# One of three conv projections moved from 96-matmul chunks to seven-product steps, and a new order of attention work per head

### Which function is being tuned?

```python
def sb_attend(q, k, v, q_pos, k_pos):
    z = jnp.einsum('bqhd,bkhd->bhqk', q, k).astype(jnp.float32) * SB_SCALE
    visible = (k_pos[None, :] < q_pos[:, None])[None, None]
    log_1m_beta = jnp.where(visible, jax.nn.log_sigmoid(-z), 0.0)
    after = lax.cumsum(log_1m_beta, axis=3, reverse=True) - log_1m_beta
    w = jnp.where(visible, jnp.exp(jax.nn.log_sigmoid(z) + after), 0.0)
    return jnp.einsum('bhqk,bkhd->bqhd', w.astype(v.dtype), v)

def layer(h, attend, conv_state, w_in, w_out, ...):
    xn = rms_norm(h, g_pre_mix)
    proj = jnp.einsum('btd,de->bte', xn, w_in)
    q, k, v, gate_b, gate_c, conv_in = jnp.split(proj, SPLITS, axis=-1)
    attn = attend(q, k, v).reshape(b, t, ATTN_WIDTH)
    conv_y, conv_last = short_conv(gate_c * conv_in, conv_state, conv_w)
    mix = jnp.concatenate([group_rms_norm(attn, g_attn_out, HEAD_DIM),
                           group_rms_norm(gate_b * conv_y, g_conv_out, CONV_GROUP)], axis=-1)
    h = h + rms_norm(jnp.einsum('bte,ed->btd', mix, w_out), g_post_mix)
    ...
```

### Which lines change?

The gate_c projection leaves the units. It is made as four further seven-product steps (SEVEN_STEPS is 16 and IN_STEPS is 14, where IN_STEPS was 10), stored to the DRAM scratch, loaded back per group by `load_c` and multiplied by rstd twice by `scale_c`. A unit then has two chunks with eight points in place of three with twelve. The pieces stand at new points: the norm sums of the head before move from point 12 of its own unit to point 3 of the next, the transposes of v, of the ends and of k to 4, 5 and 6 (k directly ahead of the exponents, which stay at point 6), the conv norm from 8 to 7, attention's weights times values from 9 to 8, behind the transposes of the next head's cached keys, which use bank a. ScalarE and VectorE have their work in a matching new order. Behind the last unit, MIX_ORDER and the places of the last norms change: the last head's norm sums at step 6 and the last group's at step 13 of the loop, which was step 7.

```diff
     SLOTS = 4
-    PAIR_T = 12
+    PAIR_T = 8
     FRONT = 4
     FRONT_T = 2 * FRONT
     IN_T = FRONT_T + PAIR_T * GROUPS // 2
     QKV_STEPS = 3 * HEADS // 2
-    IN_STEPS = QKV_STEPS - FRONT // 2
+    SEVEN_STEPS = QKV_STEPS + GROUPS // 2
+    IN_STEPS = SEVEN_STEPS - FRONT // 2
     OUT_T = 4 * KC + 6
...
                   for part in ("hi", "lo")]
-        qkv_scr = nc.dram_tensor("qkv_scr", (P, QKV_STEPS, 2, T), F32, kind="Internal").ap()
+        qkv_scr = nc.dram_tensor("qkv_scr", (P, SEVEN_STEPS, 2, T), F32, kind="Internal").ap()
         sp_hi, sp_lo = (ff[:, :, :].rearrange("p f t -> p (f t)")[:, 0:ZW] for ff in (ff_hi, ff_lo))
...
             return 3 * j + {B21: 1, T1: 2, T4: 3}[q]
-        MIX_ORDER = list(range(7)) + [8, 9, 10, 7] + list(range(11, KC))
+        MIX_ORDER = list(range(7)) + list(range(8, KC - 1)) + [7, KC - 1]
+
+        def kc_bank(i):
+            return bank_a if i else bank_d
         def mix_rounded(c):
...
                 for k in range(PAIR_T):
-                    u, c, half = k // 6, k % 6 // 2, k % 2
-                    at_col = 3 * AW + c * GROUPS * P + (2 * p + u) * P
+                    u, c, half = k // 4, k % 4 // 2, k % 2
+                    at_col = 3 * AW + 2 * c * GROUPS * P + (2 * p + u) * P
                     load(phase, k, w_in_v[:, TK * half:TK * (half + 1), at_col:at_col + P])
...
                 half, n = {IN_B11: (0, 0), IN_B12: (0, 1), IN_B21: (1, 0), IN_B22: (1, 1)}[b]
-                at_col = HEAD_COLS[s % 3] + (2 * (s // 3) + n) * P
+                if s < QKV_STEPS:
+                    at_col = HEAD_COLS[s % 3] + (2 * (s // 3) + n) * P
+                else:
+                    at_col = 3 * AW + GROUPS * P + (2 * (s - QKV_STEPS) + n) * P
                 sp.dma_start(in_raw[:, b, :].rearrange("p (k n) -> p k n", k=TK),
...
                     pe.wait_ge(o_copied, a)
-                    pe.wait_ge(norm_log, 2 * a - 1)
                 into(bank_a, kT[:, 0:P], qT[:, NMETA:TP], start=True)
...
                 for j in range(2):
-                    mm = turn(bank_d[:, j * P:(j + 1) * P], kc_tok[:, j, :], P)
+                    mm = turn(kc_bank(i)[:, j * P:(j + 1) * P], kc_tok[:, j, :], P)
                 mm.then_inc(kc_turned, 1)
...
             def unit(p, u, i):
-                conv_before, att = 2 * i - 1, 2 * i
-
-                def begin_keys():
+                att_before, conv_before = 2 * i - 2, 2 * i - 1
+
+                def att_norm():
+                    pe.wait_ge(abs_ready, i + 1)
+                    norm_sums(att_before, o_copied, i)
+
+                def keys_and_exponents():
                     turn_main(kT, k_turned, (ends_copied, i + 1), (ends_copied, i + 1))
+                    exponents(i)
                 def conv_norm():
                     pe.wait_ge(w_made, i + 1)
                     norm_sums(conv_before, k_copied, i + 1)
+                def cache_and_attend():
+                    if i + 1 < HEADS:
+                        turn_cache(i + 1, w_made, i + 1)
+                    attend(i, (norm_log, conv_before + 1) if i else (k_copied, 1))
+
                 at_point = {
                     1: lambda: scores(i),
-                    3: lambda: turn_main(vT, v_turned, (qkv_scaled, i + 1), (norm_log, att - 1) if i else (kc_copied, 1)),
-                    4: lambda: turn_ends(i),
-                    5: begin_keys,
-                    6: lambda: exponents(i),
-                    9: lambda: attend(i, (norm_log, conv_before + 1) if i else (k_copied, 1)),
+                    4: lambda: turn_main(vT, v_turned, (qkv_scaled, i + 1), (norm_log, att_before + 1) if i else (kc_copied, 1)),
+                    5: lambda: turn_ends(i),
+                    6: keys_and_exponents,
+                    8: cache_and_attend,
                 }
                 if i:
-                    at_point[8] = lambda: conv_norm()
-                if i + 1 < HEADS:
-                    at_point[11] = lambda: turn_cache(i + 1, o_copied, i + 1)
-                at_point[12] = lambda: norm_sums(att, *((kc_copied, i + 2) if i + 1 < HEADS else (o_copied, i + 1)))
-                for c in range(3):
+                    at_point[3] = att_norm
+                    at_point[7] = conv_norm
+                for c in range(2):
                     points = [at_point.get(4 * c + m, lambda: None) for m in range(1, 5)]
-                    chunk((PAIR_T, p, FRONT_T), 6 * u + 2 * c, FRONT + 3 * i + c, points, c == 0)
+                    chunk((PAIR_T, p, FRONT_T), 4 * u + 2 * c, FRONT + 2 * i + c, points, c == 0)
             turn_cache(0, cols_ready, 1)
...
                     out_part(e, c // TK, [c % TK])
-                if at == 7:
+                if at == 6:
+                    norm_sums(HEADS + GROUPS - 2, o_copied, HEADS)
+                if at == 13:
                     last_norm_and_rows()
...
                 act.dma_start(qkv, qkv_scr[:, 3 * (i // 2):3 * (i // 2) + 3, i % 2, :]).then_inc(qkv_loaded, 16)
+            def load_c(i):
+                if i:
+                    act.wait_ge(chunk_copied, FRONT + 2 * i)
+                act.dma_start(cT, qkv_scr[:, QKV_STEPS + i // 2, i % 2, :]).then_inc(c_loaded, 16)
+
             def store_head(prompt, sample, i, src, done):
...
             load_cache(vc_v, 0, vc, vc_loaded)
+            load_c(0)
             for k in range(2):
                 round_weights((PAIR_T, 0, FRONT_T), k)
             in_finish(IN_STEPS - 1)
             round_weights((PAIR_T, 0, FRONT_T), 2)
             for j in range(2):
-                act.wait_ge(in_stored[j], 16 * QKV_STEPS // 2)
+                act.wait_ge(in_stored[j], 16 * SEVEN_STEPS // 2)
             def unit(p, u, i):
-                conv_before, att = 2 * i - 1, 2 * i
-                for s in range(6):
-                    if s == 0 and i:
-                        norm_factor(att - 2)
-                    if s == 1:
-                        soft_finish(i)
-                    round_weights((PAIR_T, p, FRONT_T), 6 * u + s + LEAD)
-                    if s == 0:
-                        soft_begin(i)
-                        act.wait_ge(kc_turned, i + 1)
-                        if i + 1 < HEADS:
-                            load_cache(kc_v, i + 1, kc_tok, kc_loaded)
-                    if s == 1:
-                        softplus_high(i)
-                    if s == 2:
-                        if i:
-                            square_mix(y_conv[:, :], conv_before, (conv_step, 4 * i))
-                        act.wait_ge(k_copied, i + 1)
-                        act.wait_ge(ends_copied, i + 1)
-                        store_head(kp, ks, i, ktok, k_stored)
-                        store_head(vp, vs, i, vtok, v_stored)
-                        if i + 1 < HEADS:
-                            act.wait_ge(k_turned, i + 1)
-                            load_qkv(i + 1)
-                    if s == 3:
-                        weights_of(i)
-                        if i:
-                            norm_factor(conv_before)
-                    if s == 5:
-                        square_mix(buf_g[:, LATE], att, (o_copied, i + 1))
-                        if i + 1 < HEADS:
-                            act.wait_ge(o_ready, i + 1)
-                            load_cache(vc_v, i + 1, vc, vc_loaded)
+                att_before, conv_before = 2 * i - 2, 2 * i - 1
+
+                def tile(s):
+                    round_weights((PAIR_T, p, FRONT_T), 4 * u + s + LEAD)
+
+                if i:
+                    square_mix(buf_g[:, LATE], att_before, (o_copied, i))
+                    load_cache(vc_v, i, vc, vc_loaded)
+                    load_c(i)
+                tile(0)
+                soft_begin(i)
+                act.wait_ge(kc_turned, i + 1)
+                if i + 1 < HEADS:
+                    load_cache(kc_v, i + 1, kc_tok, kc_loaded)
+                soft_finish(i)
+                if i:
+                    norm_factor(att_before)
+                softplus_high(i)
+                tile(1)
+                tile(2)
+                if i:
+                    square_mix(y_conv[:, :], conv_before, (conv_step, 4 * i))
+                act.wait_ge(v_copied, i + 1)
+                act.wait_ge(ends_copied, i + 1)
+                store_head(vp, vs, i, vtok, v_stored)
+                tile(3)
+                act.wait_ge(k_copied, i + 1)
+                store_head(kp, ks, i, ktok, k_stored)
+                if i + 1 < HEADS:
+                    act.wait_ge(k_turned, i + 1)
+                    load_qkv(i + 1)
+                weights_of(i)
+                if i:
+                    norm_factor(conv_before)
             for i in range(HEADS):
...
                     .then_inc(mix_hi, 1)
-            for c in MIX_ORDER[:TK - 1]:
+            for c in MIX_ORDER[:10]:
                 mix_high(c)
+            square_mix(buf_g[:, LATE], end - 2, (o_copied, HEADS))
+            for c in MIX_ORDER[10:KC - 2]:
+                mix_high(c)
```

(113 more changed lines are left out.)

### What does the profiler show before the change?

The page is one execution under the profiler, slowest core; times in us unless marked ns, Lnnn a source line. Parts: engine busy times, 40 slices in busy tenths (PEclk is TensorE's granted clock), DMA queues, the critical chain, the costliest instruction groups (busy, mean ns, idle before and its releaser), DMA issues.

```text
span 2357.8 us, 42411 instructions
## 1 busy us (share of the span) xinstructions
PE 2330.6 (99%) x18072; PEld 2293.8 (97%) x18072; DVE 1693.4 (72%) x1957; ACT 1097.2 (47%) x1391; POOL 80.8 (3%) x154
## 2 busy tenths in 40 slices
PE   8999999999999999999999999999999999999999
PEld 7999999999998999999999999999999999999998
DVE  7866544544446578877777777777777788888887
ACT  4444445555555455444444444444444433333346
POOL 0000000000012110000000000000000000000012
PEclk9999999999999999999999999999999999999999
DMA  8454443233326775244443544435444785653562
GB/s 247 139 161 145 120 119 95 87 118 95 92 76 197 207 214 172 87 159 141 152 145 127 170 141 141 157 123 174 141 130 159 264 286 175 228 200 112 181 211 90
DMA packets 373455, 364.13 MB, mean 154 GB/s; under 512 B 9900, under 2 KB 324676, under 8 KB 372756
## 3 DMA queue, kind: packets, MB, share of 16 engines
q1 hardware_dynamic: 337648, 293.53, 40.3%
q10 hardware_dynamic: 35620, 67.89, 7.9%
HBM read 293.50 MB, written 67.88 MB: 153 GB/s over the span
## 4 chain that ended last, share of the span: by engine, by line
PE 91%; DVE 4%; DMA 2%; ACT 1%; issue 1%; SPq 0%; POOL 0%; ACTq 0%; DVEq 0%
PE ps L1274 37%; PE ps L1338 18%; PE ps L581 12%; PE ps L1097 8%; PE ps L1157 7%; PE ps L960 4%; PE ps L1221 2%; PE ps L904 2%; DMA ff_lo_scr<-hid_lo 1%; DMA w_raw<-in_w_out_dram 1%; DVE w_lo L567 1%; DVE in_s L2079 0%; DVE in_s_raw L2090 0%; ACT w_hi L561 0%; PE ps L1231 0%
## 5 line engine op out<-in xcount | busy, mean ns | idle before, releaser
L1274 PE MATMUL ps<-xs,t_hi 128*128 128x272 f32 x4672 | 885.3, 289 | 3.5 <-ACT m L1772 3.5
L1274 PEld LDWEIGHTS ps<-xs,t_hi 128*128 128x128 f32 x4672 | 735.5, 189 | 3.7 <-issue 3.7
L1274 PE MATMUL ps<-xs,t_lo 128*128 128x272 f32 x2336 | 676.7, 290 | 0.0
L2314 DVE TENSOR_TENSOR t_lo<-panel,t_hi 128x1024 fp32r<-128x1024 f32 (+1 forms) x396 | 474.5, 1199 | 212.5 <-ACT t_hi L1737 209.4
L1737 ACT CAST t_hi<-panel 128x1024 fp32r<-128x1024 f32 (+1 forms) x396 | 403.6, 1020 | 429.5 <-PE ps L1338 228.1
L1338 PE MATMUL ps<-xd,t_hi 128*128 128x272 f32 x2464 | 466.8, 289 | 3.3 <-DVE y_left L2494 1.1
L1274 PEld LDWEIGHTS ps<-xs,t_lo 128*128 128x128 f32 x2336 | 440.1, 188 | 0.0
L1338 PEld LDWEIGHTS ps<-xd,t_hi 128*128 128x128 f32 x2464 | 386.9, 188 | 4.6 <-issue 4.6
L1338 PE MATMUL ps<-xd,t_lo 128*128 128x272 f32 x1232 | 355.6, 289 | 0.0
L1338 PEld LDWEIGHTS ps<-xd,t_lo 128*128 128x128 f32 x1232 | 231.7, 188 | 0.0
L567 DVE TENSOR_TENSOR w_lo<-w_raw,w_hi 128x1024 fp32r<-128x1024 f32 x86 | 104.7, 1219 | 138.7 <-ACT w_hi L561 138.7
(11 more groups left out here) (262 smaller groups left out, 3346.4 us busy)
## 6 DMA issues: line engine op xcount, KB each, us to landing
panel<-in_w_gate_dram SPq DMA_DIRECT2D x43, 1024.0 KB, 5.1
panel<-in_w_up_dram SPq DMA_DIRECT2D x42, 1024.0 KB, 7.1
panel<-in_w_down_dram SPq DMA_DIRECT2D x32, 1024.0 KB, 7.3
in_raw<-in_w_in_dram SPq DMA_DIRECT2D x48, 512.0 KB, 4.4
w_raw<-in_w_in_dram SPq DMA_DIRECT2D x48, 512.0 KB, 4.0
ff_hi_scr<-hid_hi SPq DMA_DIRECT2D x22, 952.0 KB, 4.5
ff_lo_scr<-hid_lo SPq DMA_DIRECT2D x22, 952.0 KB, 7.4
w_raw<-in_w_out_dram SPq DMA_DIRECT2D x36, 512.0 KB, 4.5
```

Of the source, the lines that this page charges most:

```text
L1274: mm = nc.tensor.matmul(out, w[:, k, :], xs[x][:, part, k, :], start=begins and k == 0 and w is hi and part == 0, stop=k == KH - 1 and w i ...
L2314: V.tensor_tensor(tile_of(t_lo, i), raw_tile(i), tile_of(t_hi, i).bitcast(F32), ALU.subtract)\
```

### What were the times without the change?

| what | value |
|---|---|
| time, median of 3 runs | 2359.93 us (2358.80 to 2360.49) |
| the profiled execution's own time | 2359.53 us |
| its span | 2357.8 us |
| TensorE busy | 2330.6 us (99%) |
| VectorE busy | 1693.4 us (72%) |
| ScalarE busy | 1097.2 us (47%) |
| GpSimd busy | 80.8 us (3%) |
| TensorE's granted clock (mean over the core) | 0.999 |

### What happened to the run time?

Change in run time: -0.34%.

The changed kernel takes 2351.97 us (median of 6 runs, 2350.82 to 2354.61) against 2360.07 us for the kernel before on the same chip (6 runs): a ratio of 0.9966, 95% interval 0.9956 to 0.9977, or 8.1 us less.

What follows compares the result with a forecast made beforehand. TensorE, busy throughout the units, was taken as the bound, so the number of matmuls counts. Terms: -12 (matmuls) + 2 (unit waits) + 2 (tail) - 2 (interruptions) = -10 us, giving 2350 us, range 2344 to 2358 us.

Steps and rivals of the forecast that it cites:

- the count of matmuls: Units and seven-product steps: 768 matmuls go (about 99.5 us), 672 come (87.5 us), a net 12 us less.
- The waits in the units: Behind the softplus split in each shorter unit: 0 to 0.5 us of wait a head, 2 us in all.
- a rival in which eight heads each wait 2 us: Units: ScalarE's chain and the next scores miss 39 us; with the tail about 2364 us; chance of slower 0.05.
- The fewer interruptions of the chunks: Chunks in the units: seven points in use, not nine, give back about 2 us, an estimate.
- The tail: Behind the last unit: last norm sums at step 13, one step of matmuls as cover, 2 us more.

### Why was the prediction right, and which of its terms were not?

Forecast were 2350 us, a gain of 10 us, in a range from 2344 to 2358 us; measured were 2351.97 us and a gain of 8.1 us.

**The main cause is the count of matmuls on an engine that never stands still there.** The gate_c projection in eight chunks was 768 matmuls; in four seven-product steps it is 672. The prediction put 99.5 us for those that go and 87.5 us for those that come. Between the same landmarks of the two traces the units became 99.6 us shorter and the steps 86.4 us longer. On the chip, the changed kernel with the four steps left out took 2264.87 us, 87.1 us less; with 768 other matmuls then put into the units, as many as gate_c had there, it took 2364.05 us, 99.2 us more again. The difference of the two last changes, 12.1 us, is what the net 96 matmuls gain before the tail takes its part. The new order by itself is not where the gain comes from: that last kernel, the new order with the old count, was 4.2 us slower than the kernel before.

**The waits in the units** were put at 2 us in all, with a rival in which eight heads each wait 2 us. The trace after shows 0.8 us of wait in the units, against 0.2 us before and 0.4 us at their very end; with the four steps left out it shows none. A likely reason is that ScalarE and VectorE have room, being busy 181.3 and 171.2 us in the 309.5 us of the units; that is argued and not tested. The rival fell.

**The fewer interruptions of the chunks**, put at 2 us given back, gave nothing that can be seen. That term rested on no row. The new order with the old count of matmuls has the fewer interruptions and nothing of the saving: its units took 408.6 us against 409.1 us before, and 0.6 us of work, the last head's norm sums, had moved out of them. The two errors in the units, a wait too long and a gift too large, cancelled by luck.

**The tail, the start of the output projection behind the last unit, is the term that was mis-sized.** The prediction had 2 us for it, with the mechanism of the wait right: the last norm sums come with one step of matmuls left to cover the factor, the mix and the split of the last chunk. The output projection took 5.1 us more, and the slow clock behind the wait had no term at all. The timeline of the changed kernel shows the chain that TensorE then waits for (start, duration, engine, line, operation, idle before):

```profile
708.28 1.28 ACT L1458 ACT_TABLE_LOAD   x1
...
709.95 0.29 ACT L1458 ACTIVATE buf_e<-ps,eps 128x32 f32<-128x32 f32 x1 [0.39 <-PE ps L969]
710.14 0.68 ACT L1459 ACTIVATE buf_e<-ps,eps 128x512 f32<-128x512 f32 x1
710.84 1.28 ACT L1461 ACT_TABLE_LOAD   x1
712.13 0.66 ACT L1461 ACTIVATE buf_e<-buf_e 128x544 f32<-128x544 f32 x1
712.69 1.03 ACT L567 CAST w_hi<-w_raw 128x1024 fp32r<-128x1024 f32 x1
713.75 1.22 DVE L573 TENSOR_TENSOR w_lo<-w_raw,w_hi 128x1024 fp32r<-128x1024 f32 x1 [4.77 <-ACT w_hi L567]
714.90 0.78 DVE L1965 SCALAR_TENSOR_TENSOR wide<-y_conv,cols,buf_e 128x544 f32<-128x544 f32 x1
715.76 0.42 ACT L1678 CAST mx_hi<-wide 128x272 fp32r<-128x272 f32 x1 [2.04 <-DVE wide L1965]
716.21 0.44 DVE L2242 TENSOR_TENSOR mx_lo<-wide,mx_hi 128x272 fp32r<-128x272 f32 x1 [0.54 <-ACT mx_hi L1678]
...
716.71 0.60 PE L1172 MATMUL ps<-mx_hi,w_hi 128*128 128x272 f32 x1 [5.92 <-DVE mx_lo L2242]
```

From the first logarithm at 709.95 us to the matmul at 716.71 us are 6.8 us. The kernel before has the same chain, with the same weight tile in it:

```profile
717.70 0.29 ACT L1436 ACTIVATE buf_e<-ps,eps 128x32 f32<-128x32 f32 x1
...
720.45 1.03 ACT L561 CAST w_hi<-w_raw 128x1024 fp32r<-128x1024 f32 x1
721.51 1.22 DVE L567 TENSOR_TENSOR w_lo<-w_raw,w_hi 128x1024 fp32r<-128x1024 f32 x1 [3.92 <-ACT w_hi L561]
722.65 0.78 DVE L1941 SCALAR_TENSOR_TENSOR wide<-y_conv,cols,buf_e 128x544 f32<-128x544 f32 x1
...
724.46 0.40 PE L1157 MATMUL ps<-mx_hi,w_hi 128*128 128x272 f32 x1 [1.98 <-DVE mx_lo L2207]
```

From 717.70 to 724.46 us are again 6.8 us. So the chain did not grow; its cover shrank. Between the norm sums and the wait stood 42 matmuls before, seven steps of six, and 6 after, one step: 36 fewer, at 0.126 us from start to start, are 4.5 us. The logarithm follows the norm sums 0.6 us sooner after, its table being loaded already, and the wait grew by 3.9 us, from 1.98 to 5.92 us. The other wait of 1.9 us is gone.

Of the chain after, 2.1 us, from the end of the exponential at 712.79 to the mix at 714.90 us, pass while a weight tile is rounded and split ahead of the mix in ScalarE's and VectorE's order, though the factor is ready; no run puts the tile behind the mix. 1.28 us are a table load between logarithm and exponential. The Trainium skill says of these queues, in "PSUM — Partial Sum Buffer", section "Engine vs sequencer instructions", that those of ScalarE and VectorE are strict first in, first out; the rows above agree, with the mix starting only as the 1.22 us split ends. Of the table load, the Trainium skill's "ScalarE: Activation LUTs", section "Table sets: the hidden batching unit", says that a logarithm followed by an exponential needs one load; here a load stands ahead of each of the two, 1.28 us each, and the measurement decides.

The 5.1 us of the output projection divide so, by one profile of each kernel:

- Waits, +2.7 us: 6.8 us after (5.9, 0.6 and 0.3) against 4.1 us before (1.9, 2.0 and 0.2).
- The last head's norm sums, +0.6 us: they moved out of the units into this stretch, the matmuls from 701.71 to 702.31 us. The units gained as much, so this costs nothing in all.
- The lower clock behind the wait, +2.8 us: the 27 distances between starts from 716.71 to 722.96 us sum to 6.25 us, where 27 of 0.126 us are 3.4 us.
- Pauses in front of weight tiles, -1.0 us: before had three, 33, 42 and 46 us behind its first matmul of this stretch. After has none there. The middle one:

```profile
750.34 0.28 PE L1157 MATMUL ps<-mx_hi,w_lo 128*128 128x272 f32 x1
750.85 0.36 PE L1157 MATMUL ps<-mx_hi,w_hi 128*128 128x272 f32 x1 [0.22 <-DVE w_lo L567]
```

So the waits alone, 2.7 us, came near the 2 us of the term. What it left out is the clock. What the clock costs in the end is less sure than the 2.8 us: with the wait filled by 40 idle matmuls the granted clock stayed at 1.00 and the output projection was 1.0 us shorter, with pauses in front of weight tiles back, but the kernel took 2352.90 us, no less than the 2351.97 us of the changed one. With the last group's norm left out the wait fell to 3.8 us, the output projection took 4.6 us less and the kernel 2348.58 us, 3.4 us less.

So the sum by what was measured is: units -99.6, steps +86.4, tail +5.1, which is -8.1 us; forecast were -99.5, +87.5, and +2 for each of the units' waits and the tail with -2 for interruptions, which is -10 us.

### What carries over to other kernels?

Where one engine has no idle time, a change of its instruction count can be priced from the distance between two starts in the trace, and here it was right to about 1 us in 100; the rest of the error lay in the one stretch where the engine waits. Price such a stretch by following its chain instruction by instruction, including what stands ahead of it in the queues of the engines that it passes, and set against it the matmuls that are left to cover it: here the chain stayed at 6.8 us and its cover fell from 42 matmuls to 6. Then ask whether the longer wait will lower the clock of the matmuls behind it. A gain for which no row can be named should be entered as zero.

### What did the runs show of the hardware?

One idle stretch of 5.9 us took TensorE's granted clock to 0.50, while the two waits of 1.9 and 2.0 us before, 7 us of matmuls apart, left it at 1.00. The wait of 3.8 us in the kernel without the last norm also took it down (0.56 in the window from 712 to 715 us). The lower level reaches past the wait. In the timeline of TensorE alone, after:

```profile
718.01 0.43 PE L1172 MATMUL ps<-mx_hi,w_lo 128*128 128x272 f32 x1
718.24 0.43 PE L1172 MATMUL ps<-mx_hi,w_hi 128*128 128x272 f32 x1
...
725.23 0.29 PE L1172 MATMUL ps<-mx_hi,w_hi 128*128 128x272 f32 x1
725.36 0.29 PE L1172 MATMUL ps<-mx_lo,w_hi 128*128 128x272 f32 x1
```

The starts lie 0.227 us apart at the lower level and 0.126 us at the full one. The Trainium skill, "TensorE: Matmul & The Clock Gate", section "What's actually happening", names just these two levels, 1.2 and 2.4 GHz, and the trace agrees. The 27 distances from 716.71 to 722.96 us cost about 2.8 us more than at full clock. A kernel that kept its clock there was only 1.0 us shorter at the end of the output projection, by one profile of each, and waited 1.2 us for weights right behind; its median time was no better.
